# Fourteen modulation blocks of the second layer made in the first layer's router part, and norms without GpSimd

**Trace summary.** The page is one execution under the profiler, slowest core; times in us unless marked ns, Lnnn a source line. Parts: engine busy times, 40 slices in busy tenths (PEclk is TensorE's granted clock), DMA queues, the critical chain, the costliest instruction groups (busy, mean ns, idle before and its releaser), DMA issues.

```text
span 1628.4 us, 25393 instructions
## 1 busy us (share of the span) xinstructions
PE 1479.8 (91%) x9116; PEld 1219.1 (75%) x9116; DVE 873.2 (54%) x1526; ACT 704.0 (43%) x1139; POOL 137.7 (8%) x167
## 2 busy tenths in 40 slices
PE   5999998989999689999969999988999997899985
PEld 3879897777888577776659798976878975777763
DVE  1763454353534557677657445453443357577766
ACT  3453425352224544566353535254512246456652
POOL 0001300000000121110210101000000001201012
PEclk7899998999999899999969999989999998999998
DMA  9423654332335058999583143424223340889982
GB/s 335 176 82 129 240 204 153 117 112 79 114 128 179 2 210 290 331 350 357 197 314 104 65 167 109 156 99 156 90 101 102 125 157 1 301 314 353 341 315 91
DMA packets 81756, 295.05 MB, mean 181 GB/s; under 512 B 10824, under 2 KB 11128, under 8 KB 80224
## 3 DMA queue, kind: packets, MB, share of 16 engines
q1 hardware_dynamic: 66528, 236.79, 41.0%
q0 software_dynamic: 15104, 56.65, 9.5%
HBM read 266.48 MB, written 29.61 MB: 182 GB/s over the span
## 4 chain that ended last, share of the span: by engine, by line
PE 68%; DVE 12%; DMA 8%; ACT 5%; issue 3%; DVEq 2%; ACTq 1%; POOLq 1%; SPq 0%; PEldq 0%
PE psum L979 6%; PE psum L980 6%; PE psum L981 6%; PE psum L1368 5%; PE psum L1490 4%; PE psum L1492 4%; PE psum L1491 4%; DMA ring<-units_in 3%; PE psum L1013 3%; DMA ring<-units_ada 3%; PE psum L1483 2%; DVE ring_lo L2390 2%; PE psum L1528 2%; PE psum L998 2%; PE psum L1058 2%
## 5 line engine op out<-in xcount | busy, mean ns | idle before, releaser
L2390 DVE TENSOR_TENSOR ring_lo<-ring,u_hi 128x1024 fp32r<-128x1024 f32 x116 | 142.2, 1225 | 327.7 <-ACTq L1903 324.3
L979 PE MATMUL psum<-x_hi,u_hi 128*128 128x384 f32 x736 | 261.7, 356 | 16.9 <-DVEq L2392 5.5
L980 PE MATMUL psum<-x_lo,u_hi 128*128 128x384 f32 x736 | 253.0, 344 | 0.0
L981 PE MATMUL psum<-x_hi,ring_lo 128*128 128x384 f32 x736 | 252.8, 344 | 0.0
L1902 ACT ACTIVATE u_hi<-ring 128x1024 fp32r<-128x1024 f32 x116 | 122.7, 1058 | 286.2 <-DMA ring<-units_in 242.7
L979 PEld LDWEIGHTS psum<-x_hi,u_hi 128*128 128x128 f32 x736 | 143.7, 195 | 31.6 <-issue 13.0
L980 PEld LDWEIGHTS psum<-x_lo,u_hi 128*128 128x128 f32 x736 | 143.7, 195 | 1.3
L981 PEld LDWEIGHTS psum<-x_hi,ring_lo 128*128 128x128 f32 x736 | 143.2, 195 | 0.0
L2282 DVE TENSOR_TENSOR ring_lo<-ring,w_hi 128x1024 fp32r<-128x1024 f32 x92 | 112.8, 1226 | 37.8 <-ACTq L1806 29.9
L1805 ACT ACTIVATE w_hi<-ring 128x1024 fp32r<-128x1024 f32 x92 | 97.5, 1060 | 54.9 <-DMA ring<-units_moe 41.6
L1058 PE MATMUL psum<-ring,condS 128*32 128x128 f32 x1536 | 65.7, 312 | 29.5 <-DMA ring<-units_ada 18.0
(11 more groups left out here) (418 smaller groups left out, 2942.9 us busy)
## 6 DMA issues: line engine op xcount, KB each, us to landing
ring<-units_moe SPq DMA_DIRECT2D x126, 512.0 KB, 7.0
ring<-units_in SPq DMA_DIRECT2D x116, 512.0 KB, 3.5
ring<-units_ada SPq DMA_DIRECT2D x96, 512.0 KB, 5.0
R<-units_moe SPq DMA_DIRECT2D x66, 512.0 KB, 6.7
ring<-units_br SPq DMA_DIRECT2D x32, 320.0 KB, 2.9
ring<-units_out SPq DMA_DIRECT2D x16, 512.0 KB, 3.5
rows_by_slot<-cst POOLq DMA_DIRECT2D x14, 512.0 KB, 11.4
GR<-rows_by_slot POOLq DMA_DIRECT2D x14, 512.0 KB, 5.1
```

Of the source, the lines that this page charges most:

```text
L979: mm(o, hi[:, c], x_hi[:, k, :], start=k == 0, stop=False)
L980: mm(o, hi[:, c], x_lo[:, k, :], start=False, stop=False)
L981: i = mm(o, lo[:, c], x_hi[:, k, :], start=False, stop=k == DT - 1)
L2390: V.tensor_tensor(ring_lo[:, slot_of(u), :], ring[:, slot_of(u), :, :].rearrange("p a b -> p (a b)"), u_hi[:, n % 2, :].bitcast(F32), ALU. ...
```

**Old kernel.**

| | before |
|---|---|
| time, median of 3 runs | 1632.87 us (1631.54 to 1633.96) |
| the profiled execution's own time | 1630.18 us |
| its span | 1628.4 us |
| granted TensorE clock, mean of the span | 0.949 |
| busy: PE, DVE, ACT, POOL | 1479.8, 873.2, 704.0, 137.7 us |

**Reference program.**

```python
mod_lat = (jax.nn.silu(c) @ w_ada[l] + b_ada[l])[:, None, :]       # likewise mod_ctx from c_ctx
...
s1, sc1, g1, s2, sc2, g2 = jnp.split(mod, 6, axis=-1)
h = layer_norm(x) * (1.0 + sc1) + s1
hy, wq, wk, wv, rq, rk, rv, rg, cq, ckv, krope, gate_cols = split_columns(h @ p['w_in'])
... # four mixers, gates, merged
x = layer_norm(ALPHA * x + g1 * (merged @ p['w_out']), p['ln1_g'], p['ln1_b'])
h2 = layer_norm(x) * (1.0 + sc2) + s2
return layer_norm(ALPHA * x + g2 * moe(h2, p), p['ln2_g'], p['ln2_b'])
```

**Modification.** Blocks 0 to 13 of layer 2 leave that layer and are loaded and multiplied in layer 1. Their units go to places that hold nothing live in the router part (parts of the mixers' buffers and of the ring). Eight units are multiplied after the transposes of the first tile, in place of the filling matmuls there; twenty more in five jobs `xr0` to `xr4`, two ahead of `rt` and three behind `cn`; the rows become columns in `xc0` (8 columns, between `rt` and `rl`) and `xc1` (20 columns, ahead of the experts). The fills at `rt` and `cn` are gone in layer 1, the one ahead of the first expert stays. Layer 2 begins with `hT` and keeps ten blocks between its mixers' stages; its `hT` gets a fill after the first tile's transposes. VectorE does the scaling and shifting that GpSimd did; at a layer's end all three sums come first, ScalarE makes the statistics of two tiles, and the first tile's returned expert rows are scaled and added one step earlier.

```diff
+EARLY_BLOCKS = 14
+EARLY_UNITS = ADA_UNITS * EARLY_BLOCKS
+EARLY_ROUND, EARLY_LOADS = 8, 8
+EARLY_JOBS = (EARLY_UNITS - EARLY_ROUND) // 4
...
+def stages(layer):
+    first = EARLY_BLOCKS if layer else ADA_FIRST
+    blocks = iter([None] * (first - ADA_FIRST) + list(range(first, ADA_BLOCKS)))
...
+    s = [] if layer else [ada(n) for n in range(ADA_FIRST)] + [mod(n) for n in range(ADA_FIRST)]
...
+    s += [] if layer else [("xr0", [], ["xr0"]), ("xr1", [], ["xr1"])]
+    s += [("rt", [], ["rt"])] + ([] if layer else [("xc0", [], ["xc0"])]) + [
           ("rl", [], ["rl"]),
           ("hb", [], [f"hb{t}{h}" for t in range(NT) for h in range(2)]),
           ("cn", [], ["cn"])]
+    s += [] if layer else [(f"xr{i}", [], [f"xr{i}"]) for i in range(2, EARLY_JOBS)] + [
+        ("xc1", [], ["xc1"])]
...
 # SyncE, behind the loads of layer 1's mixers
+                if l == 0:
+                    sp.wait_ge(filled[bank("oD2")], filling(l, "oD2"))
+                    load_early(0)
+                    load_early(1)
...
+                    job = f"out{NT - 1}1"
+                    sp.wait_ge(filled[bank(job)], filling(l, job))
+                    load_early(6)
+                    load_early(7)
+                    for i in range(EARLY_LOADS, EARLY_BLOCKS):
+                        if i < EARLY_LOADS + 3:
+                            sp.wait_ge(early_used, {8: 2, 9: 4, 10: 8}[i])
+                        elif i == EARLY_LOADS + 3:
+                            sp.wait_ge(filled[bank("xr0")], filling(l, "xr0"))
+                        else:
+                            sp.wait_ge(filled[bank("xr1")], filling(l, "xr1"))
+                        load_early(i)
                 sp.wait_ge(order_ready, nth(l, order_ready, 1))
...
                     elif s < MIX_SLOTS:
-                        wait_read(sp, l, UNITS[max(i for i in range(s, len(UNITS), MIX_SLOTS))])
+                        wait_read(sp, l, units[max(i for i in range(s, len(units), MIX_SLOTS))])
+                        if l == 0 and s < 2:
+                            job = f"xr{EARLY_JOBS - 1}"
+                            sp.wait_ge(filled[bank(job)], filling(l, job))
...
 # TensorE
+                def early_modulation(i, o):
+
+                    pe.wait_ge(early_loaded[i // 2 % EARLY_LOADS], 16 * (i // 2 // EARLY_LOADS + 1))
+                    settle(pe)
+                    w = early_place[i // 2][:, i % 2, :].rearrange("p (a b) -> p a b", a=DT)
+                    for k in range(DT):
+                        r = slice(GROUP * (k % GROUPS), GROUP * (k % GROUPS + 1))
+                        last = mm(o[r, :], condS[:, k, :], w[:, k, :], start=k < GROUPS, stop=k >= DT - GROUPS,
+                                  skip_group_check=True)
+                    return last
...
-                    if name in FILL_STAGE:
+                    if name in FILL_STAGE and (l or name not in ("rt", "cn")):
                         fill(js[0], FILL_STAGE[name], slice(0, 256))
...
-                            if name == "h2T" and t == 0:
+                            if name == "h2T" and t == 0 and l == 0:
+                                for n in range(EARLY_ROUND):
+                                    early_modulation(n, psum[:, n, TOK:512]).then_inc(early_used, 1)
+                                pe.wait_ge(early_rows_ready, 1)
+                            elif t == 0 and l:
                                 fill(js[0], FILL_TILE, slice(TOK, 512), free=False)
...
 # ScalarE
+            def statistics(t):
+
+                act.wait_ge(sum_ready, nth(l, sum_ready, t + 1))
+                F(xn1[:, t, :], X[:, t, :], ACT.Copy, scale=-1.0 / D, accum_out=nmean[:, t, 0:1])
...
+                F(xn1[:, t, :], X[:, t, :], ACT.Square, bias=nmean[:, t, 0:1], accum_out=v)
...
             def norms_of_mixers():
 
                 load_ln_exp()
-                centre(0)
+                rsqrt(0, 1, next_var()).then_inc(rstd_ready, 1)
+                plain_norm(xn2, 0, next_var(), own_sums=True)
                 rsqrt(1, 2, next_var()).then_inc(rstd_ready, 1)
-                plain_norm(xn2, 0, nth(l, affine_ready, 1), own_sums=True, made=affine_ready)
                 rsqrt(2, 3, next_var()).then_inc(rstd_ready, 1)
+                if l == 0:
+                    act.wait_ge(early_used, EARLY_ROUND)
+                    F(early_rows[0].rearrange("p (a b) -> p a b", a=EARLY_ROUND), psum[:, :, TOK:512], ACT.Copy)
+                    act.drain().then_inc(early_rows_ready, 1)
                 plain_norm(xn2, 1, next_var(), own_sums=True)
                 plain_norm(xn2, 2, next_var())
...
 # VectorE
             def update_of_mixers(js):
 
                 scaled_sum(js, g1bc, 0)
-                variance(0, 0, negative=True)
+                variance(0, 0)
+                norm_rows(0, lnr)
+                dve.sem_inc(var_ready, 1)
                 scaled_sum(js, g1bc, 1)
...
             def update_of_experts():
 
-                last_sum(0)
-                variance(0, 0)
-                last_sum(1)
-                variance(1, 1, negative=True)
-                norm_rows(0, lnr2)
+                for t in range(NT):
+                    last_sum(t)
+                    if t < 2:
+                        dve.sem_inc(sum_ready, 1)
+                variance(2, 2)
                 if l < DEPTH - 1:
+                    norm_rows(0, lnr2, by_act=True)
                     dve.sem_inc(var_ready, 1)
...
 # GpSimd
-                def affine(t, rows, turn):
-
-                    pool.wait_ge(centred_ready, nth(l, centred_ready, turn))
-                    nc.gpsimd.tensor_tensor(X[:, t, :], X[:, t, :], rows[:, 0, :], ALU.mult)
-                    pool.drain()
-                    nc.gpsimd.tensor_tensor(X[:, t, :], X[:, t, :], rows[:, 1, :], ALU.add)
-                    pool.drain().then_inc(affine_ready, 1)
```

More of the change, by code:

```diff
@@ L111, in mod @@
     return (f"m{n}", [], [f"m{n}"])
-def stages():
-    blocks = iter(range(ADA_FIRST, ADA_BLOCKS))
+def stages(layer):
+    first = EARLY_BLOCKS if layer else ADA_FIRST
+    blocks = iter([None] * (first - ADA_FIRST) + list(range(first, ADA_BLOCKS)))
     def block():
         n = next(blocks)
-        return [ada(n)] + ([mod(n - 1)] if n > ADA_FIRST else [])
-    s = [ada(n) for n in range(ADA_FIRST)] + [mod(n) for n in range(ADA_FIRST)] + [
+        if n is None:
+            return []
+        return [ada(n)] + ([mod(n - 1)] if n > first else [])
+    s = [] if layer else [ada(n) for n in range(ADA_FIRST)] + [mod(n) for n in range(ADA_FIRST)]
+    s += [
          ("hT", [], [f"hT{d}" for d in range(DT)]),
@@ L178, in stages @@
           ("out", [f"out{k}" for k in range(DT)], [f"out{t}{h}" for t in range(NT) for h in range(2)]),
-          ("h2T", [], [f"h2T{d}" for d in range(DT)]),
-          ("rt", [], ["rt"]),
+          ("h2T", [], [f"h2T{d}" for d in range(DT)])]
+    s += [] if layer else [("xr0", [], ["xr0"]), ("xr1", [], ["xr1"])]
+    s += [("rt", [], ["rt"])] + ([] if layer else [("xc0", [], ["xc0"])]) + [
           ("rl", [], ["rl"]),
@@ L196 @@
             + [f"g{d}{b}" for d in range(DT) for b in range(4)])
-SPLIT_UNITS = [u for u in UNITS if u in IN_UNITS]
+SPLIT_UNITS = [u for _, us, _ in stages(0) for u in us if u in IN_UNITS]
 HALF_UNITS = [u for u in SPLIT_UNITS if reader(u) is None]
[L202 to L215, removed]
@@ L218, with __init__, split_stages, place_free @@
[L218 to L222, removed]
+class Layer:
+    def __init__(self, layer):
+        self.stages = stages(layer)
+        self.units = [u for _, us, _ in self.stages for u in us]
+        self.jobs = [j for _, _, js in self.stages for j in js]
+        self.unit_at = {u: i for i, u in enumerate(self.units)}
+        self.units_before = [len(self.units[s::MIX_SLOTS]) if s < MIX_SLOTS else 0 for s in range(MOE_SLOTS)]
+        self.job_at = {j: i for i, j in enumerate(self.jobs)}
+        self.jobs_before = [len(self.jobs[b::BANKS]) for b in range(BANKS)]
+        self.split_at = self.split_stages()
+        for (at, _, _), (then, _, _), (later, _, _) in zip(self.stages, self.stages[1:], self.stages[2:]):
+            if at.startswith("gate") and then[0] == "p":
+                self.split_at[later] = self.split_at.pop(at) + self.split_at[later]
+    def split_stages(self):
+        at, read, n = {}, set(), 0
+        def place_free(u):
+            i = self.unit_at[u] - MIX_SLOTS
+            return i < 0 or self.units[i] in read
+        for name, us, _ in self.stages:
+            at[name] = []
+            for more in ([], us[:-1]):
+                read |= set(more)
+                while (name[0] not in "ampo" and n < len(SPLIT_UNITS) and (n < 2 or SPLIT_UNITS[n - 2] in read)
+                       and place_free(SPLIT_UNITS[n])):
+                    at[name].append(SPLIT_UNITS[n])
+                    n += 1
+            read |= set(us)
+        assert n == len(SPLIT_UNITS)
+        return at
@@ L223 @@
```

(123 more changed lines are left out.)

145 lines of the change are left out of this document (86 added, 59 removed).

**Forecast.** The prediction took the norms to bound the layer boundary, VectorE layer 2's router part, and TensorE's added work to cost layer 1's; -13 - 15 - 6 - 2 + 6 = -30 us gave 1603 us, range 1590 to 1617.

**Outcome.** Run time went down by 1.0%.

The changed kernel takes 1613.49 us (median of four runs, 1612.28 to 1614.42) against 1632.2 us of the kernel before (median of four, the three runs above and one more of 1628.26). By the medians that is 18.7 us less; the ratio is 0.9895, with a 95% interval from 0.9875 to 0.9915, which is 17 us less (14 to 20). The time lies inside the forecast's range, about ten above the likeliest value. The profiled executions show 1628.4 us of span before and 1611.8 us after, so the traces account for 16.6 us.

The account below looks back on a forecast made before the run.

Parts of the forecast that it names:

- The stretch between the layers: Boundary of layers 1 and 2: modulation blocks' loads and columns leave, norms bound it, transposes end some 13 us earlier.
- Layer 2's mixers: Six of sixteen blocks go: some 9 us of TensorE's work, 6 us more from shorter waits for projection units.
- Layer 1's router part: Behind the counts, 15 to 30 us of TensorE against 11.5 available; experts give part back; 6 us lost.
- The earlier adding of the returned rows: End of layer 2: the earlier sum of returned rows, together with the faster VectorE pass, saves about 6 us.
- The end of layer 2: VectorE pass of 3.20 us takes 1.28 without GpSimd beside it; with the earlier sum about 6 us go.
- Layer 2's router part: Only 2 us less, since VectorE becomes its limit as GpSimd's part moves there.
- The way to a slower kernel: Fourteen early 1 MB transfers delay experts' weights; with slow TensorE, layer 1's experts start 40 us late: 1642 us; slower 0.03.

**Why the prediction was right in its direction and range, and ten microseconds short.**

The main cause of the gain (18.7 us by the medians, 16.6 in the traces) is that layer 2's modulation blocks no longer stand in layer 2: in the traces the stretch between the layers became 13.2 us shorter and layer 2's mixers 14.0, of which layer 1 takes 13.1 back. With eight blocks made early the stretch between the layers fell from 35.7 to 22.5 us and the mixers of layer 2 kept their length (500.2 us against 498.8); with all fourteen the mixers took 484.8 us. With only the norms changed and all blocks in layer 2, the kernel took as long as before (a ratio of 1.0001, 0.9975 to 1.0027), and the stretch between the layers 36.0 us.

Point by point:

- The stretch between the layers, forecast at 13 us less: right in mechanism and size, 13.2 us from layer 1's last down products to VectorE's first scaling of layer 2's input. The loads and the columns went out of the chain of waits, and the norms took their place. The last tile's norm was forecast for 831 to 833 us, 17.5 to 19.5 us after the last down products of the kernel before; it ended 18.5 us after them (843.9 and 825.4 us).
- Layer 2's mixers, forecast at 15 us less: right, 14.0 us, if not in its parts. The forecast had 9 us of TensorE's work and 6 of waits for projection units; TensorE's busy time fell by 11 us (472.3 to 461.2) and its idle time by 3. Such waits fell from 6.3% to 4.3% of the chain, but the one that the forecast named, of 5.39 us, stayed (5.41). About 2 of the 14 us are the clock and so luck: TensorE had half of it for 23.9 us there, and for 28.1 before, and by an estimate half of such time is lost.
- Layer 1's router part, forecast at 6 us lost, after the experts had given back part of what 15 to 30 us of TensorE's work cost where 11.5 were available: mis-sized. The work was 21.2 us (12 units, 20 columns and the fill), inside the forecast; the router part lost 7.6 us net, and the experts gave nothing back (1.4 us more). The price is 10.2 us against a kernel with the norms alone. It lies behind the counts, where 12.8 us of units and columns were put ahead of a fill of 8.4 us that stayed; 2.8 us had been idle there. The units ahead of the counts cost nothing: the counts came 30.3 us after the output projection with them and 30.2 without. The kernel with the norms alone was 2.6 us faster than before there, which the forecast counted in layer 2 only.
- The earlier adding of the returned rows, forecast as a part of the gain at a layer's end: the step that failed. In layer 1 the rows landed 0.2 us after the end of the last gate-up (797.03 + 7.07 = 804.1 against 803.9 us), and ScalarE, which has that step ahead of two tiles' gates in its program, waits 2.61 us for them first; TensorE idled for 4.4 us in two pieces and then ran for 4 us at half its clock. That stretch grew from 17.4 to 21.5 us; with this part alone undone it took 17.2 us. In layer 2 the rows had landed in time, and the stretch was 0.4 us shorter than before in the changed kernel's trace, but about 1 us longer in three other runs with the same step.
- The end of layer 2, forecast at 6 us less: mis-sized, 1.4 us behind the last down products. The VectorE pass of 3.20 us beside GpSimd did become one of 1.28 us, but all three tiles' norms now stand behind the last sum: six passes, 8.2 us with their gaps, of VectorE alone. From the last down products VectorE took 12.2 us to its end, instead of 13.3.
- Layer 2's router part, forecast at 2 us less: nothing (42.25 to 42.47 us). The first tile's transposes come 6 us sooner after the output projection, but the third tile's do not, since VectorE has each tile's norm in turn; the counts came 29.9 us after the projection, and 29.7 before.
- The way to a slower kernel, early transfers that push the experts' weights back by 40 us (which by the forecast's own 1603 us is 1643, not 1642): it did not come. The last early load of the changed kernel was issued at 565.7 us, and the first expert's weights were asked for 36.5 us after the output projection, 38.7 before. SyncE's timelines, first the kernel before, then the changed one:

```profile
583.93 1.40 SPq L942 DMA_DIRECT2D ring<-units_moe  x3
...
580.68 1.54 SPq L1037 DMA_DIRECT2D ring<-units_moe  x3
```

Against the forecast of 30 us less, the traces show 16.6. The 13.4 between them are 4.2 us at the end (1.8 for 6, with the down products), 4.1 at the last expert of layer 1, 2.9 in layer 1's router part and experts (8.9 lost for 6), 2.2 in layer 2's router part and 1.0 in its mixers, less about 1 in all the rest.

**What to carry to other kernels.**

Work that depends on nothing can be moved into any stage, but it is free only ahead of a wait that is already there: the sixteen units put ahead of the counts cost nothing, the twelve behind them with their columns cost 10 us, in the same stage and on the same engine. When real work comes ahead of filling matmuls, ask again what the fill is worth: without it the router part was 6.1 us shorter, 2 us of which went again in the expert's first matmuls at half the clock, and the whole time is not shown to have fallen. A step moved earlier in an engine's program moves its wait, and its own length, ahead of what stands behind it: put it behind the work that others wait for.

**What the runs showed of the hardware.**

A VectorE pass over 128 x 1024 with two inputs in on-chip memory took 1.28 us by itself, 1.29 us when a GpSimd pass over such data began after it (1613.43 and 1614.34 us in the kernel before), and 3.20 us when the GpSimd pass (1621.17 to 1623.93 us) had begun before it. Two rows of the kernel before, timeline of GpSimd at the end of layer 2:

```profile
1614.34 2.58 POOL L1641 TENSOR_TENSOR X<-X,R 128x1024 f32<-128x1024 f32 x1 [22.21 <-ACTq L1768]
...
1621.17 2.76 POOL L1643 TENSOR_TENSOR X<-X,R 128x1024 f32<-128x1024 f32 x1 [4.25 <-issue]
```

VectorE's pass began at 1621.81 and ended at 1625.01, 1.08 us after GpSimd's. The Trainium skill, "SBUF — State Buffer", section "Who interferes with whom", says that a VectorE instruction with two SBUF inputs contends with a GpSimd instruction that reads SBUF, and that whoever issues first has the port pair while the other blocks; this trace agrees with it, as the pass was done about one pass's length after GpSimd had finished. At the end of layer 1 of the kernel before such a pair took 3.22 and 2.78 us (from 823.28 and 822.64 us). The six passes of the changed kernel that end layer 2, with no GpSimd pass beside them, take 1.28 us each.

The small matmuls that turn rows into columns are dear for what they move: 40 of them, two columns wide, took 4.82 us (120 ns each, at a mean clock of 0.93) in the changed kernel. The units' matmuls, which move 128 columns and use 32 columns of the array each, took 41 ns each just ahead of them (192 in 7.96 us, at a mean clock of 0.67) and 33 ns at the full clock (32 in 1.05 us, in layer 2's mixers). A unit is 16 such matmuls and has two small ones, so that a block of two units has 32 and four, and not 16 and two as the description of the kernel has it. Making a unit's columns (0.24 us) is then close to half of the cost of the unit itself at the full clock (0.53 us).
